# Attention scores of two heads' layouts: a contraction over a head's own partitions in place of masked keys over all 128

## The chip, the cores and the metric

The kernel runs on one core of one Trainium2 chip. The metric is the device time of one execution in microseconds (us). The kernel is one launch; everything is float32.

## The reference, cut to what matters

A trunk of two layers over 512 tokens of width 1024. Each layer has a combined projection into four mixers (three recurrent ones and one sparse attention, DSA), a memory cross-attention, and an expert retrieval (PEER) that gathers rows of two large tables. The change touches the scores of the sparse attention, those of its indexer, and those of the cross-attention:

```python
# DSA: 4 heads of 64 share one key of 64; the indexer has 8 heads of 32 and one key of 32
score = einsum("bths,bth->bts", relu(einsum("bthd,bsd->bths", iqb, ik)), iwb)
_, idx = top_k(score, 128)                 # the keys that each query may look at
s = einsum("bthd,btkd->bhtk", qb, kg) * DSA_HEAD_DIM ** -0.5
# memory cross-attention: 4 heads of 64, each with its own key, 256 memory tokens
s = einsum("bthd,bshd->bhts", q, k) * MEM_HEAD_DIM ** -0.5
```

## The kernel before, in words

Tokens are worked in four tiles of 128 (`NT = 4`, index `c`). The layer loop runs twice over the same code. Each stage is a block in which every engine has its own hand-written order of instructions, with semaphore waits between them; a block ends for all engines together.

`project_and_attend` runs the input projection on TensorE as a fixed list of units `u` (eight matmuls each, lines 420 and 423) and puts pieces of the sparse attention between them. After unit 11 the queries, the key (twice side by side, `kd2`) and the index key (four times side by side, `ik4`) are transposed (line 335), so that features lie on partitions: a query tile holds two heads of 64 (or four index heads of 32) one under the other, and the key stands on partitions 0 to 63 and again on 64 to 127 (the index key four times). Since a matmul contracts over all 128 partitions, VectorE makes masked copies of the keys: two of the key (`km`, line 567) and four of the index key (`ikm`, line 569), each zero outside one head's partitions.

`DSA_TILE = (12, 18, 24, 31)` says after which unit the scores of tile `c` are issued: heads 0 and 1 after unit `first`, heads 2 and 3 one unit later (`scores`, line 358, one matmul a head). The head's probabilities are transposed one unit after (`transpose`, line 370) and weighed one after that (`weigh`, line 380). The eight index scores of the next tile (`index`, line 345) come in two groups of four, two and three units after `first`. Scores and index scores write two PSUM banks in turn, so that the third of a group waits until ScalarE has taken the first away (line 435). The index scores feed VectorE's sum over heads (line 508) and the search of the 128 best keys (lines 513 and 514), after which the tile's scores get their bias (line 582).

`cross_attention` does the same for the memory: transposes (lines 1444 and 1447), masked copies of the keys (`km`, line 1517, two instructions) on VectorE beside two query copies on ScalarE (line 1488), and then a loop over 16 pairs of tile and head. In it TensorE issues `score(n)` (line 1411), `transpose(n - 2)` (line 1420) and `weigh(n - 3)` (line 1430). `score(0)` to `score(2)` stand side by side; every later one stands alone between the others.

A float32 matmul shows as two TensorE instructions in the trace.

`gla`, which is not changed, is drawn on for its order on TensorE: twelve matmul instructions of shape 128x512 (line 1240) in turn with groups whose outputs take only 32 of the array's columns (line 1269: at two column places, line 1277: at four).

Of the kernel before, what the change touches and what calls it, by code (L numbers as in the profile page):

```python
# [21 lines left out]
ALU = mybir.AluOpType  # L22
# [3 lines left out]
P = 128  # L26
D, T, L = 1024, 512, 2
# [5 lines left out]
MEM = 256  # L33
# [173 lines left out]
def bc(ap, axis, n):  # L207

    shape = list(ap.shape)
    shape.insert(axis, n)  # L210
    return ap.unsqueeze(axis).broadcast_to(shape)
# [78 lines left out]
def project_and_attend(K, l, hT, tmp):  # L290
# [5 lines left out]
    nc = K.nc  # L296
# [7 lines left out]
    iq = K.at(M_IQ, 2, T)  # L304
# [2 lines left out]
    ssq, rinv = tmp(NT, 6), tmp(NT, 6)  # L307
    kd2, ik4 = tmp(NT, P), tmp(NT, P)
    taps = K.at(tmp.p - 2 * T, 2, T)
    qf, km, ikm = tmp(2, T), tmp(2, T), tmp(4, T)  # L310
    iw = tmp(NT, 8)
    score, work, rl = tmp(T), tmp(T), tmp(2, T)
    m8, mb, sb = tmp(8), tmp(T), tmp(2, T)
    mx, den, rden = tmp(2), tmp(16), tmp(16)
    ident = K.con("ident")
    hm64, hm32 = K.con("hm64"), K.con("hm32")
    h4 = lambda a: a.rearrange("p (h d) -> p h d", h=H)
    q_tm, k_tm, ik_tm = tm[:, :, TM_Q:TM_Q + 256], tm[:, :, TM_K:TM_K + 64], tm[:, :, TM_IK:TM_IK + 32]
    v_tm = tm[:, :, TM_DV:TM_DV + 64]
    PAIR, PT, PV = PROJECT_BANKS, PROJECT_BANKS + 2, PROJECT_BANKS + 4  # L320

    with nc.Block() as block:
        @block.sync
        def _(sp):
            for n in range(NSLOT, len(SEGS)):
                sp.wait_ge(K.pe_done, K.mark("pe", ("segment", n - NSLOT)))
                load_segment(K, sp, l, n)
# [10 lines left out]
        def index(pe, p, n):  # L338
            c, h = n // 8, n % 8
            if h < 2:  # L340
                pe.wait_ge(K.dve_done, K.mark("dve", ("dsa biased", 4 * (c - 1) + 2 + h)))
            else:
                pe.wait_ge(K.act_done, K.mark("act", ("dsa relu", n - 2)))
            w = (c + 1) * P
            p.inc(nc.tensor.matmul(K.ps[:, PAIR + n % 2, 0:w], iq[:, h // 4, c * P:(c + 1) * P], ikm[:, h % 4, 0:w],
                                   start=True, stop=True), ("dsa index", n))

        def scores(pe, p, n):
            c, h = n // H, n % H
            if n < 2:  # L350
                pe.wait_ge(K.act_done, K.mark("act", "dsa q"))
                pe.wait_ge(K.dve_done, K.mark("dve", "dsa keys"))
            elif h < 2 and c:
                pe.wait_ge(K.act_done, K.mark("act", ("dsa relu", 8 * c + 6 + h)))
            else:
                pe.wait_ge(K.dve_done, K.mark("dve", ("dsa biased", n - 2)))
            w = (c + 1) * P
            p.inc(nc.tensor.matmul(K.ps[:, PAIR + n % 2, 0:w], qf[:, h // 2, c * P:(c + 1) * P], km[:, h % 2, 0:w],
                                   start=True, stop=True), ("dsa scores", n))

        def transpose(pe, p, n):
# [173 lines left out]
        def outputs(dve, v, c):  # L535
            n = 4 * c
            dve.wait_ge(K.act_done, K.mark("act", ("dsa exp", n + 3)))
            v.link(nc.vector.reciprocal(rden[:, n:n + 4], den[:, n:n + 4]))
            dve.wait_ge(K.pe_done, K.mark("pe", ("dsa pv", n + 3)))
            v.inc(nc.vector.tensor_tensor(h4(y[:, c, 768:D]), h4(K.ps[:, PV, 0:256]), bc(rden[:, n:n + 4], 2, HD), ALU.mult), ("dsa y", c))  # L540

        @block.vector
        def _(dve):
            v = Steps(K, "dve", dve)
            v.inc(nc.vector.memset(ci[:, :, 0:3], 0.0))
            dve.wait_ge(K.act_done, K.mark("act", "dsa squares"))
            for c in range(NT):
                v.inc(nc.vector.tensor_reduce(ssq[:, c, 0:5], sq[:, c, 0:320].rearrange("p (h d) -> p h d", d=HD), AX.X, ALU.add))
                v.inc(nc.vector.tensor_reduce(ssq[:, c, 5:6], sq[:, c, 320:352], AX.X, ALU.add))
            v.own()  # L550
            v.inc(nc.vector.tensor_scalar(ssq[:, :, 0:5], ssq[:, :, 0:5], 1.0 / HD, EPS, ALU.mult, ALU.add))
            v.link(nc.vector.tensor_scalar(ssq[:, :, 5:6], ssq[:, :, 5:6], 1.0 / 32, EPS, ALU.mult, ALU.add), "dsa mean")
            dve.wait_ge(K.act_done, K.mark("act", "dsa root"))
            v.link(nc.vector.reciprocal(rinv.rearrange("p a b -> p (a b)"), rinv.rearrange("p a b -> p (a b)")))
            for c in range(NT):
                v.inc(nc.vector.tensor_tensor(h4(q_tm[:, c, :]), h4(q_tm[:, c, :]), bc(rinv[:, c, 0:4], 2, HD), ALU.mult))
                v.inc(nc.vector.scalar_tensor_tensor(k_tm[:, c, :], k_tm[:, c, :], rinv[:, c, 4:5], K.par("k_norm"), ALU.mult, ALU.mult))
                v.inc(nc.vector.scalar_tensor_tensor(ik_tm[:, c, :], ik_tm[:, c, :], rinv[:, c, 5:6], K.par("ik_norm"), ALU.mult, ALU.mult))
            v.own()
            for c in range(NT):  # L560
                v.inc(nc.vector.tensor_tensor(h4(q_tm[:, c, :]), h4(q_tm[:, c, :]), bc(K.par("q_norm"), 1, H), ALU.mult))
                v.inc(nc.vector.tensor_copy(kd2[:, c, :].rearrange("p (r d) -> p r d", r=2), bc(k_tm[:, c, :], 1, 2)))
                v.inc(nc.vector.tensor_copy(ik4[:, c, :].rearrange("p (r d) -> p r d", r=4), bc(ik_tm[:, c, :], 1, 4)))
            v.inc(nc.vector.tensor_scalar(iw, tm[:, :, TM_IW:TM_IW + 8], 8 ** -0.5 * 32 ** -0.5, None, ALU.mult), "dsa rows")
            dve.wait_ge(K.pe_done, K.mark("pe", "dsa transposes"))
            for j in range(2):
                v.inc(nc.vector.tensor_scalar(km[:, j, :], K.ps[:, PAIR + 2, :], hm64[:, j:j + 1], None, ALU.mult))
            for j in range(4):
                v.inc(nc.vector.tensor_scalar(ikm[:, j, :], K.ps[:, PAIR + 3, :], hm32[:, j:j + 1], None, ALU.mult), "dsa keys")
            v.own()  # L570
            for c in range(NT):
                w = (c + 1) * P
                if c:
                    best_keys(dve, v, c)
                    outputs(dve, v, c - 1)
                else:
                    v.link(nc.vector.tensor_copy(mb[:, 0:P], K.con("valid")))
                for n in range(4 * c, 4 * c + 4):
                    dve.wait_ge(K.pe_done, K.mark("pe", ("dsa scores", n)))
                    if n >= 2:  # L580
                        dve.wait_ge(K.act_done, K.mark("act", ("dsa exp", n - 2)))
                    v.link(nc.vector.scalar_tensor_tensor(sb[:, n % 2, 0:w], K.ps[:, PAIR + n % 2, 0:w], HD ** -0.5, mb[:, 0:w],
                                                          ALU.mult, ALU.add), ("dsa biased", n))
                    v.inc(nc.vector.tensor_reduce(mx[:, n % 2:n % 2 + 1], sb[:, n % 2, 0:w], AX.X, ALU.max, negate=True),
                          ("dsa max", n))
                convolve(dve, v, c)
            outputs(dve, v, NT - 1)
            convolve(dve, v, NT)
# [795 lines left out]
def cross_attention(K, l, hT, kv, tmp):  # L1384

    nc = K.nc
    x = K.at(M_X, NT, D)
# [1 line left out]
    wo = K.at(M_XW + 6144, 2, D)  # L1389
    qkv, sq = kv.qkv, kv.sq  # L1390
    ssq, rinv = tmp(24), tmp(24)
    qf, kf, km = tmp(2, T), tmp(2, MEM), tmp(2, 2, MEM)
    mx, den, rden = tmp(4), tmp(16), tmp(16)
    tmp = Temps(K, M_Y, M_XW)
    pr, pt = tmp(4, MEM), tmp(2, MEM)
    o, of = tmp(NT, 256), tmp(2, T)
    ident, hm64 = K.con("ident"), K.con("hm64")
    hd = lambda a: a.rearrange("p c (h d) -> p (c h) d", h=H)
    with nc.Block() as block:
        @block.sync  # L1400
# [6 lines left out]
        def score(pe, p, n):  # L1407
            c, h = n // H, n % H
            if n >= 4:
                pe.wait_ge(K.act_done, K.mark("act", ("x exp", n - 4)))  # L1410
            p.inc(nc.tensor.matmul(K.ps[:, n % 4, 0:MEM], qf[:, h // 2, c * P:(c + 1) * P], km[:, h // 2, h % 2, :],
                                   start=True, stop=True), ("x scores", n))

        def transpose(pe, p, n):
# [20 lines left out]
        def _(pe):  # L1435
# [15 lines left out]
            for n in range(19):  # L1451
                if n < 16:
                    score(pe, p, n)
                if 2 <= n < 18:
                    transpose(pe, p, n - 2)
                if n >= 3:
                    weigh(pe, p, n - 3)
# [46 lines left out]
        def _(dve):  # L1504
            v = Steps(K, "dve", dve)
# [7 lines left out]
                                                 ALU.mult, ALU.mult))  # L1513
            v.inc(nc.vector.tensor_tensor(hd(qkv[:, 4:6, :]), hd(qkv[:, 4:6, :]), bc(K.par("xk_norm"), 1, 8), ALU.mult), "x normed")
            dve.wait_ge(K.pe_done, K.mark("pe", "x transposes"))
            for j in range(2):
                v.inc(nc.vector.tensor_scalar(km[:, :, j, :], K.ps[:, 2, :].rearrange("p (i n) -> p i n", i=2), hm64[:, j:j + 1], None,
                                              ALU.mult), "x keys")
            for c in range(NT + 1):
                for n in range(4 * c, 4 * c + 4 if c < NT else 0):  # L1520
                    dve.wait_ge(K.pe_done, K.mark("pe", ("x scores", n)))
# [5 lines left out]
                n = 4 * c - 4  # L1527
# [430 lines left out]
```

## Time and profile before

| | |
|---|---|
| median of 3 runs | 4031.66 us (4027.0 to 4036.56) |
| span of the profiled execution, first to last instruction | 4023.5 us |
| instructions | 40343 |
| TensorE busy | 3170.5 us (79%) |
| VectorE busy | 2566.6 us (64%) |
| ScalarE busy | 1044.5 us (26%) |
| GpSimd busy | 2011.4 us (50%) |
| moved by DMA | 1138.90 MB, mean 283 GB/s |

The time is that of the whole execution; for the profiled one only the span is given. The shares of busy time are means over stages with different limits, so they don't say what a stage waits for.

### The profile page before, as it was taken

What the parts mean: (1) busy time and instruction counts of PE and PEld (TensorE: products, weight loads), DVE (VectorE), ACT (ScalarE), POOL (GpSimd) and SP (SyncE); (2) the same over time, 40 slices, a digit from 0 to 9 for tenths busy, and PEclk for the clock granted to TensorE, in tenths of its full rate; (3) what the DMA queues carried; (4) which work ended last, traced back from release to release, by engine and by line L of the source; (5) the groups of instructions that cost most, each with busy time, mean ns of one, the idle gap of its engine ahead of it and who ended that gap; (6) DMA issues with size and microseconds to landing.
All of it is one profiled execution on the core that took longest, in us unless ns stands there. A gap on an engine that the chain in (4) does not pass through costs nothing. (4 is left out here: it accounts for less than half of the span.)

```text
span 4023.5 us, 40343 instructions
## 1 busy us (share of the span) xinstructions
PE 3170.5 (79%) x10524; PEld 1743.6 (43%) x10524; DVE 2566.6 (64%) x6022; ACT 1044.5 (26%) x2258; POOL 2011.4 (50%) x2052
## 2 busy tenths in 40 slices
PE   7988775787878787887889787758787877878787
PEld 5648453333334333333355484533343333334333
DVE  1755735677676767677527457356767677776765
ACT  2341222222222222222223413222222222222222
POOL 0000002777777777777600000037777777777775
PEclk9988887888988888888999888878888898889888
DMA  3100122999999999999821001239999999999998
GB/s 128 53 0 1 42 105 91 408 407 408 407 404 409 409 407 409 409 409 407 356 98 46 1 1 42 105 138 408 409 409 409 402 409 409 407 407 409 407 408 330
DMA packets 312005, 1138.90 MB, mean 283 GB/s; under 512 B 33520, under 2 KB 39664, under 8 KB 308720
## 3 DMA queue, kind: packets, MB, share of 16 engines
q0 software_dynamic: 294912, 1073.87, 67.2%
q1 hardware_dynamic: 17008, 63.92, 4.3%
q8 instruction: 50, 0.82, 0.1%
q14 instruction: 35, 0.29, 0.0%
HBM read 1135.56 MB, written 2.10 MB: 283 GB/s over the span
## 5 line engine op out<-in xcount | busy, mean ns | idle before, releaser
L1830 PE MATMUL ps<-arena 128*128 128x512 f32 x4096 | 1948.9, 631 | 594.1 <-ACT arena L1788 594.1
L1747 POOL DMA_INDIRECT arena<-in_peer_u,arena x1024 | 1030.9, 1007 | 1670.2 <-issue 977.7
L1721 DVE SCALAR_TENSOR_TENSOR arena<-arena 128x1024 f32<-128x1024 f32 x1024 | 1253.5, 1226 | 675.8 <-DMA arena<-in_peer_u,arena 630.7
L1830 PEld LDWEIGHTS ps<-arena 128*128 128x128 f32 x4096 | 815.1, 203 | 1614.9 <-issue 1573.9
L1754 POOL DMA_INDIRECT arena<-in_peer_v,arena x1024 | 980.3, 957 | 312.4 <-issue 291.4
L1788 ACT ACTIVATE arena<-arena 128x128 f32<-128x128 f32 x1024 | 391.2, 400 | 1180.6 <-PE ps L1830 1151.0
L420 PE MATMUL ps<-arena 128*128 128x512 f32 x448 | 196.8, 596 | 4.4 <-PEq L223 4.4
L1783 ACT ACTIVATE arena<-arena 128x16 f32<-128x16 f32 x64 | 13.9, 218 | 698.0 <-DVE arena L1721 698.0
L423 PE MATMUL ps<-arena 128*128 128x212 f32 (+3 forms) x768 | 165.5, 371 | 0.0
L423 PEld LDWEIGHTS ps<-arena 128*128 128x128 f32 x768 | 142.9, 190 | 21.7 <-issue 5.1
L1653 PEld LDWEIGHTS ps<-arena 128*128 128x128 f32 x1088 | 135.0, 196 | 34.2 <-issue 34.1
L1653 PE MATMUL ps<-arena 128*128 (+1 forms) x1088 | 135.9, 279 | 2.5 <-ACT arena L1669 2.5
L420 PEld LDWEIGHTS ps<-arena 128*128 128x128 f32 x448 | 85.1, 190 | 110.6 <-issue 110.0
L1240 PE MATMUL ps<-arena 128*128 128x512 f32 x192 | 89.6, 619 | 1.4 <-ACT arena L1215 1.4
L1781 ACT ACT_TABLE_LOAD x64 | 82.1, 1283 | 10.6 <-DVE arena L1710 8.8
L1721 DVE DVE_READ_ACCUMULATOR arena<-arena 128x1 f32 x1024 | 84.5, 83 | 0.0
L1783 ACT ACT_TABLE_LOAD x64 | 82.1, 1283 | 1.1
L270 PE MATMUL ps<-arena 128*128 128x128 f32 x160 | 26.4, 338 | 54.9 <-DVE arena L250 54.8
L1016 PE MATMUL ps<-arena 128*128 128x128 f32 x384 | 69.4, 275 | 0.0
L1003 PE MATMUL ps<-arena 128*128 128x128 f32 x448 | 57.6, 292 | 7.6 <-DVE arena L895 7.6
L1015 PE MATMUL ps<-arena 128*128 128x128 f32 x320 | 61.9, 275 | 0.0
L1082 ACT ACTIVATE arena<-ps 128x512 f32<-128x512 f32 x48 | 28.7, 599 | 122.1 <-PE ps L1003 122.1
(367 smaller groups left out, 3048.5 us busy)
## 6 DMA issues: line engine op xcount, KB each, us to landing
arena<-in_w_in SPq DMA_DIRECT2D x18, 1024.0 KB, 4.7
arena<-in_peer_u,arena POOLq DMA_INDIRECT x1024, 6.6
arena<-in_peer_v,arena POOLq DMA_INDIRECT x1024, 6.7
arena<-in_w_out SPq DMA_DIRECT2D x2, 4096.0 KB, 13.4
arena<-in_peer_wq SPq DMA_DIRECT2D x2, 4096.0 KB, 13.6
arena<-in_w_in SPq DMA_DIRECT2D x4, 848.0 KB, 9.7
arena<-in_w_in SPq DMA_DIRECT2D x2, 1120.0 KB, 5.1
arena<-in_w_in SPq DMA_DIRECT2D x2, 1040.0 KB, 5.5
```

The lines of the kernel that those rows point to most:

```text
L420: last = nc.tensor.matmul(K.ps[0:m, b, :], ws[:, k, j * P:j * P + m], hT[:, k, :], start=(k == 0), stop=(k == ND - 1))
L423: last = nc.tensor.matmul(K.ps[:, b, 0:w], hT[:, k, j * P:(j + 1) * P], ws[:, k, :], start=(k == 0), stop=(k == ND - 1))
L1016: last = nc.tensor.matmul(K.ps[:, bank + 1, place], p1[:, m, :], tt[:, m, :], start=True, stop=True)
L1240: last = nc.tensor.matmul(K.ps[:, 6 + u % 2, :], yt[:, i, c * P:(c + 1) * P], w[:, k, half * 512:(half + 1) * 512], start=(i == 0), stop=( ...
L1653: last = nc.tensor.matmul(K.ps[:, 2 + par, 0:P], ht[:, k, :], w[:, k, bass.ds(head * P, P)], start=(k == 0), stop=(k == ND - 1))
L1721: nc.vector.scalar_tensor_tensor(ub[g % RING_U], ub[g % RING_U], 1.0, row(h3, c), ALU.mult, ALU.mult, accum_out=dots[:, k:k + 1]).then_inc ...
L1747: pool.indirect_dma_start(ub[g % RING_U], None, K.dram["peer_u"], bass.IndirectOffsetOnAxis(idx[par][:, k:k + 1], 0)).then_inc(K.u_arrived ...
L1754: pool.indirect_dma_start(vb[g % RING_V], None, K.dram["peer_v"], bass.IndirectOffsetOnAxis(idx[par][:, k:k + 1], 0)).then_inc(K.v_arrived ...
L1781: nc.scalar.activation(ex[par], gate[par], ACT.Exp, bias=negm[par], accum_out=den[par]).then_inc(K.soft_done, 1)
L1783: nc.scalar.activation(gl, dots, ACT.Gelu_apprx_tanh).then_inc(K.gelu_done, 1)
L1788: nc.scalar.activation(diag[k % 4], ident, ACT.Copy, scale=coef[par][:, k:k + 1]).then_inc(K.diag_done, 1)
L1830: done = nc.tensor.matmul(K.ps[:, n, :], diag[k % 4], vb[g % RING_V][:, n * 512:(n + 1) * 512], start=False, stop=True, skip_group_check=True)
```

## The change

The masked copies go. The transposed keys are copied once as they are (`kf` and `ikf` in the sparse attention, `kf` in the cross-attention), and each score matmul reads 64 partitions (32 for the indexer) of queries and keys: those of its own head.

```diff
-    qf, km, ikm = tmp(2, T), tmp(2, T), tmp(4, T)
+    qf, kf, ikf = tmp(2, T), tmp(T), tmp(T)
...
-            p.inc(nc.tensor.matmul(K.ps[:, PAIR + n % 2, 0:w], iq[:, h // 4, c * P:(c + 1) * P], ikm[:, h % 4, 0:w],
+            p.inc(nc.tensor.matmul(K.ps[:, PAIR + n % 2, 0:w], iq[32 * (h % 4):32 * (h % 4) + 32, h // 4, c * P:(c + 1) * P], ikf[32 * (h % 4):32 * (h % 4) + 32, 0:w],
...
-            p.inc(nc.tensor.matmul(K.ps[:, PAIR + n % 2, 0:w], qf[:, h // 2, c * P:(c + 1) * P], km[:, h % 2, 0:w],
+            p.inc(nc.tensor.matmul(K.ps[:, PAIR + n % 2, 0:w], qf[64 * (h % 2):64 * (h % 2) + 64, h // 2, c * P:(c + 1) * P], kf[64 * (h % 2):64 * (h % 2) + 64, 0:w],
...
-            for j in range(2):
-                v.inc(nc.vector.tensor_scalar(km[:, j, :], K.ps[:, PAIR + 2, :], hm64[:, j:j + 1], None, ALU.mult))
-            for j in range(4):
-                v.inc(nc.vector.tensor_scalar(ikm[:, j, :], K.ps[:, PAIR + 3, :], hm32[:, j:j + 1], None, ALU.mult), "dsa keys")
+            v.inc(nc.vector.tensor_copy(kf, K.ps[:, PAIR + 2, :]))
+            v.inc(nc.vector.tensor_copy(ikf, K.ps[:, PAIR + 3, :]), "dsa keys")
...
-    qf, kf, km = tmp(2, T), tmp(2, MEM), tmp(2, 2, MEM)
+    qf, kf = tmp(2, T), tmp(2, MEM)
...
-            p.inc(nc.tensor.matmul(K.ps[:, n % 4, 0:MEM], qf[:, h // 2, c * P:(c + 1) * P], km[:, h // 2, h % 2, :],
+            p.inc(nc.tensor.matmul(K.ps[:, n % 4, 0:MEM], qf[64 * (h % 2):64 * (h % 2) + 64, h // 2, c * P:(c + 1) * P], kf[64 * (h % 2):64 * (h % 2) + 64, h // 2, :],
...
-            for j in range(2):
-                v.inc(nc.vector.tensor_scalar(km[:, :, j, :], K.ps[:, 2, :].rearrange("p (i n) -> p i n", i=2), hm64[:, j:j + 1], None,
-                                              ALU.mult), "x keys")
+            v.inc(nc.vector.tensor_copy(kf, K.ps[:, 2, :].rearrange("p (i n) -> p i n", i=2)), "x keys")
```

The work buffers behind the keys move to lower addresses, as the keys take less room. Nothing else of the program changes.

## Rows read from the trace of the kernel before

**Rows 1.** Busy time by stage; then TensorE's granted clock, DMA share, GB/s
```profile
35.00:263.00 228.00, 220.88 (x824) 143.18 (x824) 127.92 (x302) 65.35 (x134) 0.00 (x0) 0.99 0.12 43
...
654.00:2020.00 1366.00, 1057.81 (x2750) 498.48 (x2750) 957.64 (x2381) 330.11 (x766) 1006.09 (x1024) 0.87 0.99 394
```

**Rows 2.** Timeline, 90 to 96 us: start, duration, then engine, line, shapes
```profile
90.04 3.69 PE L423 MATMUL ps<-arena 128*128 128x260 f32 x16
...
90.25 1.41 DVE L567 TENSOR_SCALAR arena<-ps,arena 128x512 f32<-128x512 f32 x2 [2.07 <-PE ps L335]
91.57 2.72 DVE L569 TENSOR_SCALAR arena<-ps,arena 128x512 f32<-128x512 f32 x4
...
94.44 0.68 PE L358 MATMUL ps<-arena 128*128 128x128 f32 x4 [0.71 <-DVE arena L569]
```

**Rows 3.** Timelines of TensorE, ScalarE and VectorE, 606 to 612 us
```profile
609.55 2.90 PE L1411 MATMUL ps<-arena 128*128 128x256 f32 x6 [1.59 <-DVE arena L1517]
...
607.99 1.09 ACT L1488 ACTIVATE arena<-ps 128x512 f32<-128x512 f32 x2 [6.98 <-PE ps L1447]
...
607.99 1.41 DVE L1517 TENSOR_SCALAR arena<-ps,arena 128x512 f32<-128x512 f32 x2 [2.92 <-PE ps L1447]
```

**Rows 4.** Groups by shape, both layers: busy us, mean ns, idle before
```profile
L358 PE MATMUL ps<-arena 128*128 128x128 f32 x16 | 2.6, 284 | 1.4 <-DVE arena L569 1.4
...
L1349 DVE COPY arena<-ps 128x512 f32<-128x512 f32 x2 | 1.4, 692 | 2.0 <-PE ps L1328 2.0
...
L1277 PEld LDWEIGHTS ps<-arena 128*32 128x32 f32 x384 | 12.7, 127 | 11.7 <-DVE arena L1142 5.7 <-issue 3.0 <-DVE arena L1169 3.0
...
L358 PEld LDWEIGHTS ps<-arena 128*128 128x128 f32 x64 | 11.8, 208 | 7.3 <-issue 4.1 <-ACT arena L495 2.2
```

**Rows 5.** Timeline of TensorE: one projection unit pair, and part of `gla`
```profile
111.33 13.92 PE L420 MATMUL ps<-arena 128*128 128x512 f32 x32
...
471.53 1.07 PE L1269 MATMUL ps<-arena 128*32 128x128 f32 x16
472.54 5.42 PE L1240 MATMUL ps<-arena 128*128 128x512 f32 x12
477.88 1.09 PE L1277 MATMUL ps<-arena 128*32 128x128 f32 x32
478.90 5.42 PE L1240 MATMUL ps<-arena 128*128 128x512 f32 x12
```

**Rows 6.** Timeline of TensorE, one turn of the cross-attention loop
```profile
614.33 0.65 PE L1411 MATMUL ps<-arena 128*128 128x256 f32 x2
614.82 0.38 PE L1420 MATMUL ps<-arena 128*128 128x128 f32 x2
615.07 0.66 PE L1430 MATMUL ps<-arena 128*128 128x64 f32 x4
615.57 0.65 PE L1411 MATMUL ps<-arena 128*128 128x256 f32 x2
```

**Rows 7.** Timeline of TensorE around the scores of tile 2
```profile
167.38 1.45 PE L358 MATMUL ps<-arena 128*128 128x384 f32 x4
...
175.34 0.55 PE L370 MATMUL ps<-arena 128*128 128x128 f32 x3 [3.04 <-ACT arena L442]
...
176.95 2.77 PE L358 MATMUL ps<-arena 128*128 128x384 f32 x4
```

**Rows 8.** Two stretches as in rows 1: after tile 2's wait; cross-attention loop
```profile
176.90:179.70 2.80, 2.80 (x7) 1.59 (x6) 1.11 (x2) 0.63 (x3) 0.00 (x0) 0.50 0.00 0
...
609.50:631.00 21.50, 21.10 (x120) 16.85 (x121) 8.50 (x23) 14.06 (x48) 0.00 (x0) 0.91 0.00 1
```

**Rows 9.** Index scores: timeline of TensorE, and the group that empties them
```profile
103.29 2.20 PE L345 MATMUL ps<-arena 128*128 128x256 f32 x8
...
185.18 3.70 PE L345 MATMUL ps<-arena 128*128 128x512 f32 x8
...
L435 ACT ACTIVATE arena<-ps 128x512 f32<-128x512 f32 x16 | 9.6, 598 | 7.8 <-PE ps L345 7.8
```

More of the change, by code:

```diff
@@ L315, in project_and_attend @@
     ident = K.con("ident")
-    hm64, hm32 = K.con("hm64"), K.con("hm32")
     h4 = lambda a: a.rearrange("p (h d) -> p h d", h=H)
@@ L1396, in cross_attention @@
     o, of = tmp(NT, 256), tmp(2, T)
-    ident, hm64 = K.con("ident"), K.con("hm64")
+    ident = K.con("ident")
     hd = lambda a: a.rearrange("p c (h d) -> p (c h) d", h=H)
```

## The prediction, made before the changed kernel was run

> **What bounds the kernel now.** I read the table by stage first. Two thirds of the time is PEER, 1366 us in the layer shown and as much in the other, with the DMA engines at 0.99 of the time [rows 1]: the table rows set its length, the change issues nothing there, and I give it no term. The sparse attention lies in the projection stage, where TensorE is busy 220.88 of 228 us, so TensorE's own stream is the path, and each microsecond put into it or taken out moves everything behind it [rows 1]. The timelines and the waits then show the few places where TensorE stands. Before the first scores it waits 0.71 us for the masked keys [rows 2], 1.4 us over both layers [rows 4]. In tile 2 it waits 3.04 us for a chain that starts with VectorE's search of the best keys [rows 7]. The cross-attention loop is TensorE's too: a turn takes 615.57 - 614.33 = 1.24 us, its three parts follow one another without a gap, and TensorE is busy 21.10 of 21.50 us [rows 6, 8].
>
> **What is removed: VectorE's copies.** In the sparse attention six instructions of 0.70 us become two. A plain copy out of PSUM of that size takes 0.692 us [rows 4], so the keys are there about 1.4 us after 90.25, at 91.6 in place of 94.3; unit 12 keeps TensorE until 93.73 [rows 2]. The wait of 0.71 us is gone whole, and the rest of VectorE's 2.7 us buys nothing, since the next thing it does waits for TensorE's scores. In the cross-attention two instructions (1.41 us) become one (0.69), and the queries' copies on ScalarE, 1.09 us from the same start, are last in their place [rows 3]: 0.3 us. Sum: **-1.0 us a layer**. Bounds: no gain at all, and -1.0, for more than these waits isn't there.
>
> **What is changed: 56 score matmuls a layer** (16 scores and 24 index scores in the sparse attention, 16 in the cross-attention) go to 64 or 32 rows of the array. Their columns, and so their own streaming time, stay. No row of this trace shows a score on part of the rows. The nearest rows are those of `gla`, where matmuls use part of the array's columns [rows 5]. They show two things.
>
> *Going to another division of the array and back costs time.* From 472.54 to 478.90 there are 6.36 us. Twelve 128x512 instructions stream 12 x 0.430 = 5.16 us (0.430 from the 32 of line 420: 13.92 less the last one's overhang of 0.6, over 31). The 32 small ones at four places stream 32 x 0.107 / 4 = 0.85 (0.107 is a quarter of 0.430, as 128 is of 512). What is left, 6.36 - 5.16 - 0.85 = 0.35 us, is one excursion. The group at two places gives the same: 472.54 - 471.53 - 16 x 0.107 / 2 = 0.15 for the way back alone. Ordinary changes from line to line cost some 0.03. So **0.32 us** for an excursion.
>
> *Matmuls in different parts run together*: the 32 at four places take 1.09 us, in which one after another they would need 3.4 [rows 5].
>
> I count excursions. Sparse attention: per tile two pairs of scores, and two groups of four index scores for three of the tiles, 8 + 6 = 14 a layer. One of them, the first pair of tile 2, lies ahead of the 3.04 us wait and is swallowed by it [rows 7]. 13 x 0.32 = **+4.2 us**. Cross-attention: scores 0 to 2 together and 13 alone, 14. Here today's turn already holds overhead at these boundaries: from line 1411 to 1420 are 0.49 us for 0.43 of streaming, and line 1430 takes 0.12 for each instruction of 64 columns, which stream in 0.05 [rows 6]; I take off these 0.13, less the ordinary 0.03 already counted, and get 0.22. 14 x 0.22 = **+3.1 us**.
>
> The two scores of a pair go to different halves of the rows and different banks. If they run together as in [rows 5], a pair takes half its streaming: 0.21, 0.43, 0.64 and 0.85 us less for widths 128 to 512, twice each, 4.3 in all, less the 0.64 in front of the wait: **-3.6 us**. Index scores gain less. The third waits until ScalarE has emptied the first bank (0.598 us at width 512), the fourth for the second. At 512 today's four stream 3.4 us and take 3.70; side by side: 0.85 + 0.17 until both have landed, ScalarE free of the first at 1.65 and the second at 2.25, the fourth done at about 3.3, 0.27 less. At 256, where 1.7 us of streaming already take 2.20, ScalarE sets the pace and 0.05 is left; 0.15 between [rows 9]. Two groups each: **-0.9 us**.
>
> Sum of a layer: -1.0 + 4.2 + 3.1 - 3.6 - 0.9 = +1.8 us, about **+4 us** for two, on the span of 4023.5. The median of the runs is 8.2 us above that span; on it I put the same difference: **4036 us**.
>
> Bounds of the two unknown prices. An excursion can cost nothing; and it can cost 0.08 more than in `gla`, for here 128 columns of weights are loaded (0.208 us) and there 32 (0.127) [rows 4]: 27 x 0.08 = +2.2 a layer. The pairs can gain nothing; they can also gain half, if only the second instruction of one overlaps the first of the other, and the sum is then 2 x (1.8 + 2.2) = +8. I take the values of `gla`, the only rows that show a divided array.
>
> The row shows 0.35 us between different divisions. The Trainium skill, "TensorEngine Tiling (Array Packing)", section "Key Properties", says the same of rows as of columns: changing the tiling mode, not just the tile, drains TensorE. That rule speaks against this change, as every score now stands between full-array work; by it the excursions cost something, by the other reading of the unchanged column count they cost nothing and the sum would be as in the fourth case below.
>
> **The cases.**
>
> A. Excursions cost as in `gla` and pairs overlap: +4, from -1 to +9 us. For it: both are seen in one kernel, in float32. Against: seen on columns, not rows. Chance 0.42.
>
> B. Excursions cost, pairs don't overlap, for instance because the two instructions of a float32 matmul block the way. 2 x (-1.0 + 4.2 + 3.1) = +13, with the dearer weights up to +17: 4044 to 4049, slower. This is the rival on the other side. It decides from some 0.45 us an excursion, or from 0.32 on if the overlap is missing. Chance 0.20.
>
> C. The change does nothing to TensorE: rows cost as before, alone or in pairs, and only the waits go: -2 us, 4030. For it: columns stay the same. Chance 0.12.
>
> D. Excursions are free and pairs overlap: 2 x (-1.0 - 4.5) = -11 us, 4021, faster. Chance 0.16.
>
> The Trainium skill, "TensorE: Matmul & The Clock Gate", Part 3, gives 3.07x for four row tiles of 32 beside one another; it would favour A and D over B and C, and the row of `gla` (1.09 against 3.4 us) is of that size.
>
> E. The cross-attention loop loses its clock. It runs at a granted 0.91, after a wait of 1.59 us; after the wait in tile 2 the clock stood at 0.50 (1.2 in place of 2.4 GHz) and four instructions took 2.77 in place of 1.45 us [rows 3, 7, 8]. If the gaps of 0.22 us a turn held it there, 0.85 us of streaming a turn would double: 16 x 0.85 x 2 layers = +27 on top, 4060. Against: once it runs, the loop has no wait that long. Chance 0.10.
>
> **How the numbers follow.** About 0.2% (8 us) is what a measurement here can tell from no change. Faster: nearly all of D, 0.15. Slower: B, E and the upper end of A, 0.33. Within: the rest, 0.52. The range goes from D to the upper end of B, 4021 to 4049, and leaves out E and the lower part of D. A's own range is 4031 to 4041.
>
> **What would show it.** Line 358 of tile 0 starts 0.7 us earlier, with no wait for the keys. Between the last 128x280 instruction of a unit and line 358, and from 358 to the next unit, 0.1 to 0.2 us appear each time. The four instructions of a pair at width 512 take about 1.0 us, not 1.9. A turn of the cross-attention loop takes 1.46 us in place of 1.24. PEER keeps its 1366 us a layer. The prediction is wrong if rows are divided without a price, if pairs run one after another, or if the clock in the loop falls to half.

## The result and the profile after

| | before | after |
|---|---|---|
| median | 4029.98 us (4 runs, 4027.0 to 4036.56) | 4064.69 us (4 runs, 4062.96 to 4070.89) |
| ratio | | 1.0082, 95% interval 1.0067 to 1.0096 |
| span of the profiled execution | 4023.5 us | 4061.4 us |
| VectorE busy | 2566.6 us | 2557.7 us |
| TensorE busy | 3170.5 us | 3201.4 us |

The change makes the kernel 0.8% slower, some 35 us, outside the range of the prediction. Line numbers after the change are one lower in the sparse attention (358 is 357, 420 is 419, 423 is 422, 345 is 344) and three lower in the cross-attention (1411 is 1408, 1420 is 1417, 1430 is 1427, 1467 is 1464); later ones are three to five lower.

The masked keys did what was expected of them. The timeline of TensorE after the change, at the place of [rows 2]:

```profile
87.39 3.69 PE L422 MATMUL ps<-arena 128*128 128x260 f32 x16
91.01 0.49 PE L357 MATMUL ps<-arena 64*128 64x128 f32 x4
91.43 3.79 PE L422 MATMUL ps<-arena 128*128 128x260 f32 x16
```

Line 357 follows unit 12 without a wait: the 0.71 us are gone. The pair of scores takes 0.42 us up to the next unit. Its two scores ran side by side, since one after another they would stream 0.43 us alone. Pairs of width 256, 384 and 512 take 0.63, 0.85 and 1.06 us: each 128 columns add 0.21, half of what they add one after another.

The time went into the cross-attention. TensorE's timeline of its loop after the change; the first line is the three scores that stand together, the others one turn, as in [rows 6]:

```profile
606.59 2.07 PE L1408 MATMUL ps<-arena 64*128 64x256 f32 x6 [1.18 <-ACT arena L1485]
...
612.05 1.22 PE L1408 MATMUL ps<-arena 64*128 64x256 f32 x2
613.20 0.69 PE L1417 MATMUL ps<-arena 128*128 128x128 f32 x2
613.68 0.95 PE L1427 MATMUL ps<-arena 128*128 128x64 f32 x4
614.56 1.22 PE L1408 MATMUL ps<-arena 64*128 64x256 f32 x2
```

A turn takes 614.56 - 612.05 = 2.51 us, twice the 1.24 of before. The clock says why. The loop in both kernels, busy time as in rows 1 (the number after GpSimd's `0.00 (x0)` is the granted clock); before:

```profile
609.55:632.89 23.34, 22.32 (x128) 17.77 (x128) 8.93 (x24) 14.39 (x49) 0.00 (x0) 0.92 0.00 1
```

after, layer 1 and layer 2:

```profile
606.59:646.06 39.47, 38.63 (x128) 27.34 (x128) 8.83 (x24) 14.66 (x49) 0.00 (x0) 0.50 0.00 1
2627.24:2666.74 39.50, 38.65 (x129) 27.36 (x129) 8.83 (x24) 14.68 (x49) 0.00 (x0) 0.50 0.00 1
```

Both kernels enter the loop at half clock, after a wait of 7 us ahead of the transposes. Before, it rises to full after 4.0 us (the transpose at 613.52 takes 0.38 us for the 0.64 of the one at 612.24); after the change it stays at 0.50 (1.2 GHz) to the end, though TensorE shows as busy for 38.63 of 39.47 us. What follows the loop starts at half clock too. Before (transposes of the output, output projection, first transpose of PEER):

```profile
632.89 1.10 PE L1461 MATMUL ps<-arena 128*128 128x128 f32 x8 [0.59 <-DVE arena L1531]
635.16 14.00 PE L1467 MATMUL ps<-arena 128*128 128x512 f32 x32 [1.18 <-ACT arena L1501]
654.50 1.97 PE L1645 MATMUL ps<-arena 128*128 128x128 f32 x8 [5.33 <-DVE arena L1707]
```

and after:

```profile
646.06 1.97 PE L1458 MATMUL ps<-arena 128*128 128x128 f32 x8 [0.59 <-DVE arena L1526]
649.21 17.01 PE L1464 MATMUL ps<-arena 128*128 128x512 f32 x32 [1.18 <-ACT arena L1498]
671.55 1.97 PE L1640 MATMUL ps<-arena 128*128 128x128 f32 x8 [5.33 <-DVE arena L1702]
```

The sum of a layer: loop 39.47 - 23.34 = +16.1; from its end to PEER 25.5 - 21.6 = +3.9; ahead of it -0.4 (the missing copy). That is 19.6 us, and 39.2 in two layers, of a difference in span of 37.9. The rest of the kernel is 1.3 us shorter in sum, but not by the sparse attention. From unit 12 to the unit behind the first pair of tile 3 it takes 1.7 us more in each layer (in layer 1 90.04 to 226.29 before, 87.39 to 225.34 after), of which the last pair gives 0.4 back. Against this, unit 12 of layer 1 starts 2.65 us sooner (87.39 for 90.04), behind work that the change doesn't touch: that is a difference between two executions.

In the sparse attention gains and losses stand side by side. TensorE's timeline around the first pair of tile 3, before:

```profile
197.05 27.68 PE L420 MATMUL ps<-arena 128*128 128x512 f32 x64
224.57 1.88 PE L358 MATMUL ps<-arena 128*128 128x512 f32 x4
226.29 7.04 PE L420 MATMUL ps<-arena 128*128 128x512 f32 x16
```

After the change: the second half of the index scores of width 384 and the unit behind them, index scores of 512, and the same pair of scores of 512:

```profile
138.57 1.29 PE L344 MATMUL ps<-arena 32*128 32x384 f32 x4 [0.57 <-ACT arena L434]
139.79 5.74 PE L422 MATMUL ps<-arena 128*128 128x280 f32 x16
...
184.91 1.13 PE L344 MATMUL ps<-arena 32*128 32x512 f32 x4
186.72 1.61 PE L344 MATMUL ps<-arena 32*128 32x512 f32 x4 [0.68 <-ACT arena L434]
188.26 3.73 PE L422 MATMUL ps<-arena 128*128 128x256 f32 x16
...
196.56 27.79 PE L419 MATMUL ps<-arena 128*128 128x512 f32 x64
224.28 1.13 PE L357 MATMUL ps<-arena 64*128 64x512 f32 x4
225.34 7.15 PE L419 MATMUL ps<-arena 128*128 128x512 f32 x16
```

The pair at the bottom takes 1.06 us to the next unit, against 1.72 before (224.57 to 226.29). Its streaming side by side is 0.86, which leaves 0.20. That is not yet the whole excursion: the pair itself starts later and the unit behind it shows 7.15 us for 7.04. From the start of one unit to the start of the next, as the prediction counted it in `gla`, there are 225.34 - 196.56 = 28.78 us; the 64 instructions of line 419 take 27.52 (224.57 - 197.05 before) and the pair streams 0.86. So **an excursion costs 0.40 us at full clock**. The second pair gives the same: from the transposes ahead of it to the end of the unit behind it, 9.48 us before (233.17 to 242.65) and 9.02 after (232.32 to 241.34), 0.46 less, which is 0.86 less streaming and 0.40 more for the excursion.

A group of index scores of 512 takes 188.26 - 184.91 = 3.35 us, of which 0.68 is a wait for ScalarE; before it was 3.54. What lies around it takes this back: from one weighing group to the next, group and unit together, it is 8.96 us (182.88 to 191.84) and was 8.95 (183.23 to 192.18). And the unit after the first 384 group takes 5.74 us where the same sixteen instructions took 3.95: a spell at half clock, in both layers. Behind the second pair of tile 2, which starts at half clock before and after, the clock comes back later as well: that unit shows 5.20 us for 3.88, which more than takes back what the pair gained (2.77 to 1.65).

### The profile page after: what moved, and what is told of

Read it like the earlier page. It is cut to its first block and busy times, and to the rows that moved or that the text cites. A ratio compares the mean times of both kernels' runs of the same rounds, so it can differ in the third digit from the quotient of the medians.

```text
span 4061.4 us, 40333 instructions
## 1 busy us (share of the span) xinstructions
PE 3201.4 (79%) x10524; PEld 1751.5 (43%) x10524; DVE 2557.7 (63%) x6012; ACT 1041.5 (26%) x2258; POOL 2010.8 (50%) x2052
```

## The experiments

Each is timed against the kernel before on the same chip; ratios are of medians with 95% intervals. The theory: the cross-attention loop can't keep the full clock with these scores. What was open was whether the excursions or the half-used rows do it, and whether the state at the loop's entry decides.

**Only the cross-attention's part (x_only).**

```diff
# cross_attention as changed; project_and_attend as before
```

> Only the cross-attention part of the change. Theory (the loop loses its clock): the whole loss is here, some +39 us (the two layers' difference between the transposes of the cross-attention and those of PEER is 19.6 us each in the traces), turn of the loop 2.51 us, granted clock about half. Rival (the loss is in the sparse attention's excursions): a few us at most.

Measured: 4073.37 against 4034.75 us, ratio 1.0098 (1.0082 to 1.0115), +39 us. The loop takes 39.53 us at a granted 0.50 in both layers. The whole loss is here.

**Only the sparse attention's part (dsa_only).**

```diff
# project_and_attend as changed; cross_attention as before
```

> Only the sparse attention's part. Theory: within 3 us of before (the projection stage of layer 2 is 1.35 us longer after the change, that of layer 1 0.4 shorter). The prediction's own terms gave -1.0 us a layer for it, -2 in all. Rival (excursions are the loss): +10 us or more.

Measured: 4034.84 against 4034.75 us, ratio 0.9997 (0.9987 to 1.0007). Nothing to tell from no change, within some 5 us either way; the rival, +10 us or more, is out. The profiled execution is the slowest of its twelve (4026.56 to 4046.09) and shows more half clock than the whole change does: 5.02 us for the unit behind the first 512 group, where it took 3.73 there.

**An excursion ahead of each whole-row score (x_excursion).**

```diff
+            nc.tensor.matmul(K.ps[:, n % 4, 256:320], qf[0:64, h // 2, c * P:(c + 1) * P], km[0:64, h // 2, 0, 0:64], start=True, stop=True)
             p.inc(nc.tensor.matmul(K.ps[:, n % 4, 0:MEM], qf[:, h // 2, c * P:(c + 1) * P], km[:, h // 2, h % 2, :],
```

> The kernel before, its scores masked and over all 128 rows, with one small extra matmul (64 rows, 64 columns, result unused) ahead of each score. Theory 'the gaps of the excursions take the clock': the loop falls to half clock, a turn takes 2.4 us or more, +35 us. Theory 'scores on half the rows take the clock': it stays at full clock, a turn takes 1.24 + 0.22 + 0.1 = 1.6 us, +11 us.

Measured: 4086.38 us, ratio 1.012 (1.010 to 1.0139), +52 us. The loop by stretch, and a turn of it:

```profile
609.34:657.27 47.93, 47.34 (x160) 38.02 (x160) 8.92 (x24) 14.47 (x49) 0.00 (x0) 0.50 0.00 1
```

```profile
620.92 0.69 PE L1411 MATMUL ps<-arena 64*128 64x64 f32 x2
621.54 1.22 PE L1413 MATMUL ps<-arena 128*128 128x256 f32 x2
...
623.86 0.69 PE L1411 MATMUL ps<-arena 64*128 64x64 f32 x2
```

Every score is whole again, and the clock is still 0.50 from end to end; a turn takes 2.94 us. One small matmul on 64 rows a turn is enough. No run put a matmul of the same size over all 128 rows in its place, so that the division does it, and not the two added instructions, isn't shown here; in the change itself the loop has as many instructions as before (x128 in both).

**No excursion, half the rows (x_all_half).** Transposes and weighing contract over half of what they should, and odd heads use the even head's features.

```diff
-...matmul(K.ps[:, n % 4, 0:MEM], qf[64 * (h % 2):64 * (h % 2) + 64, ...], kf[64 * (h % 2):64 * (h % 2) + 64, h // 2, :],
+...matmul(K.ps[:, n % 4, 0:MEM], qf[0:64, ...], kf[0:64, h // 2, :],
-...transpose(..., pr[:, n % 4, k * P:(k + 1) * P], ident)
+...matmul(..., pr[0:64, n % 4, k * P:(k + 1) * P], ident[0:64, :], start=True, stop=True)
-...matmul(..., pt[:, n % 2, k * P:(k + 1) * P], qkv[:, 6 + k, h * HD:(h + 1) * HD], ...)
+...matmul(..., pt[0:64, n % 2, k * P:(k + 1) * P], qkv[0:64, 6 + k, h * HD:(h + 1) * HD], ...)
```

> The changed cross-attention with every matmul of the loop on rows 0 to 63, so that no excursion is left; transposes and weighing leave half of their contraction out, and odd heads use the even head's rows. Theory 'gaps': full clock, turn 1.24 us, at or below the time of before. Theory 'half the rows': half clock, turn 2.2 to 2.5 us, +30 us.

Measured: 4077.53 us, ratio 1.0099 (1.0081 to 1.0117), +43 us. The loop, and part of a turn:

```profile
610.30:652.10 41.80, 41.21 (x160) 37.98 (x161) 8.93 (x24) 14.91 (x49) 0.00 (x0) 0.50 0.00 1
```

```profile
616.32 1.17 PE L1411 MATMUL ps<-arena 64*128 64x256 f32 x2
617.28 1.06 PE L1420 MATMUL ps<-arena 64*128 64x128 f32 x4
618.13 0.95 PE L1430 MATMUL ps<-arena 64*128 64x64 f32 x4
618.88 1.17 PE L1411 MATMUL ps<-arena 64*128 64x256 f32 x2
```

Nothing leaves the half-array division inside the loop, and the clock stays at 0.50. So the two theories aren't rivals: each of the two loops, whole scores with excursions and half rows without, stays down. A plain matmul stands here for each transpose and takes twice its instructions (four in place of two), so the turn of 2.56 us isn't comparable with 2.51. As to the clock, the added instructions (x160 for x128) are a difference to the changed loop that no run took out.

**Entered at full clock (x_warm).**

```diff
+            for _ in range(7):
+                nc.tensor.matmul(K.ps[:, 3, :], wq[:, 0, 0:P], hT[:, 0, :], start=True, stop=True)
             pe.wait_ge(K.dve_done, K.mark("dve", "x normed"))
```

> The changed cross-attention with seven unused full-array matmuls in TensorE's wait of 7 us ahead of the transposes, so that the loop is entered at full clock. Theory 'the loop can't raise the clock but would keep it': full clock throughout, turn about 1.46 us, some 2 us above before. Theory 'the loop can't hold the clock': it falls within a few turns, and the time stays some +30 us above before.

Measured: 4067.22 against 4037.41 us, ratio 1.0083 (1.0068 to 1.0098), +30 us. TensorE's timeline from the transposes into the loop:

```profile
604.30 1.10 PE L1446 MATMUL ps<-arena 128*128 128x128 f32 x8 [1.07 <-DVE arena L1516]
...
607.01 1.13 PE L1411 MATMUL ps<-arena 64*128 64x256 f32 x6 [1.18 <-ACT arena L1490]
608.89 0.44 PE L1420 MATMUL ps<-arena 128*128 128x128 f32 x2 [0.75 <-ACT arena L1495]
609.26 1.20 PE L1411 MATMUL ps<-arena 64*128 64x256 f32 x2
610.40 0.69 PE L1420 MATMUL ps<-arena 128*128 128x128 f32 x2
```

The transposes and the first scores run at full clock (1.10 us for what took 1.97). At 609.3, 2.3 us into the loop and after a wait of 0.75 us, it has fallen, and it doesn't return. That the loop is entered at half clock isn't the cause. Which of the two took the clock down, the first scores or the wait of 0.75 us, one can't tell from it: in the next run that wait is 0.25 us.

**The same warm-up on the kernel before (b_warm).**

> The kernel before with the same seven matmuls. The transposes and the first turns, cold before, run at full clock: 1.3 us for the transposes and 1.4 for the first scores a layer, -5 us in all. Rival: the matmuls end late or buy nothing, 0.

Measured: 4032.75 against 4037.41 us, ratio 0.9991 (0.9982 to 1.0). The loop, both layers:

```profile
609.16:631.05 21.89, 20.29 (x128) 16.27 (x129) 8.92 (x24) 14.17 (x49) 0.00 (x0) 1.00 0.00 1
2616.53:2638.43 21.90, 20.26 (x129) 16.25 (x129) 8.93 (x24) 14.17 (x49) 0.00 (x0) 1.00 0.00 1
```

The loop of whole-row scores keeps the full clock and takes 21.89 in place of 23.34 us. This is the control of x_warm: the same entry, other scores. As to time, -4.7 us are what was expected, but the interval reaches 1.0; in layer 2 of the profiled execution the stretch behind the loop runs in part at half clock and takes 24.31 us (2638.43 to 2662.74) in place of 21.61.

**Full-array work added ahead of each score (x_filler).**

```diff
+            nc.tensor.matmul(K.ps[:, n % 4, 256:512], qf[:, h // 2, c * P:(c + 1) * P], kf[:, h // 2, :], start=True, stop=True)
```

> The changed cross-attention with an unused full-array matmul (128 rows, 256 columns) put ahead of every score. If full-array work beside the halves lets the clock rise, a turn takes 1.46 + 0.43 = 1.9 us, less than the 2.51 without it: more work, less time, +21 us against +38. If not, a turn takes 3.4 us and the time is +65.

Measured: 4104.86 us, ratio 1.017 (1.0153 to 1.0188), +67 us.

```profile
607.56:663.98 56.42, 55.83 (x161) 34.84 (x161) 8.92 (x24) 14.89 (x49) 0.00 (x0) 0.50 0.00 0
```

One more full-array matmul a turn doesn't lift the clock.

**Scores two by two (x_pairs).** Half the excursions, and a pair side by side.

```diff
-            for n in range(19):
-                if n < 16:
-                    score(pe, p, n)
...
+            for n in range(0, 20, 2):
+                for i in range(2):
+                    if n < 16:
+                        score(pe, p, n + i)
...
```

> The changed cross-attention with scores issued two by two, so that half the excursions go and a pair runs together. At half clock a turn of one head takes 2.51 less 0.43 (overlap) less 0.15 (half an excursion) = 1.9 us, +20 us. If fewer excursions let the clock rise: 1.1 to 1.2 us a head, about the time of before or below it.

Measured: 4057.09 us, ratio 1.0056 (1.0041 to 1.0071), +20 us. The loop in layer 1 and in layer 2:

```profile
609.65:634.03 24.38, 21.45 (x129) 15.62 (x129) 8.18 (x24) 14.04 (x49) 0.00 (x0) 0.83 0.00 1
2623.44:2654.02 30.58, 29.70 (x128) 23.44 (x128) 8.11 (x24) 14.59 (x49) 0.00 (x0) 0.50 0.00 1
```

The same instructions get the full clock in one layer and never in the other. Where they get it, a head takes 1.34 us, no less than the 1.24 to 1.30 of before; of two heads' 2.67 us, 0.40 is a wait for ScalarE. The profiled execution is the fastest of the four (4050.51 us, mean granted clock 0.873); the other three took 4056.63 to 4059.82 at 0.869 and 0.870, so the layer at full clock is not the usual case.

**The small matmul ahead of every second score only (x_excursion_even).**

> The kernel before with the small 64-row matmul ahead of every second score only, 8 excursions in place of 16. If the number of excursions decides, the loop gets to full clock in at least one layer, as the pairs did: +5 to +20 us. If one kind of matmul on 64 rows in the loop is enough: half clock in both layers, +40 us.

Measured: 4049.75 against 4035.18 us, ratio 1.0032 (1.0022 to 1.0043), +15 us. Layer 1, up to where the clock rises and from there on:

```profile
606.87:617.50 10.63, 10.63 (x33) 8.09 (x34) 2.12 (x5) 4.49 (x14) 0.00 (x0) 0.50 0.00 0
617.50:636.65 19.15, 17.93 (x113) 14.53 (x111) 6.80 (x19) 9.91 (x35) 0.00 (x0) 0.99 0.01 1
```

Half as many excursions, and the clock rises after 10.6 us (in layer 2 after 7.4) where the kernel before needs 4.0. Together with x_excursion it shows that their number matters while scores stay whole. While the clock is still low, this run also shows what a turn with a whole score costs at half clock:

```profile
611.52 1.06 PE L1414 MATMUL ps<-arena 128*128 128x256 f32 x2
612.37 0.63 PE L1423 MATMUL ps<-arena 128*128 128x128 f32 x2
612.80 1.01 PE L1433 MATMUL ps<-arena 128*128 128x64 f32 x4
...
615.79 0.95 PE L1433 MATMUL ps<-arena 128*128 128x64 f32 x4
616.54 1.17 PE L1414 MATMUL ps<-arena 128*128 128x256 f32 x2
```

The score takes 0.85 us, the transposes 0.43, and the weighing, with no small matmul behind it, 0.75: 2.03 us a turn, against 1.24 at full clock and 2.51 in the changed loop.

**Pairs, entered at full clock (x_pairs_warm).**

> The changed cross-attention in pairs, entered at full clock. If half the excursions is what lets the loop hold the clock, it stays at full clock in both layers, a head takes 1.34 us as in the first layer of the run with pairs: within 5 us of before. If its clock falls by chance of where it stands: +10 to +20 us as without the warm entry.

Measured: 4046.16 us, ratio 1.0022 (1.0012 to 1.0032), +11 us, the second of the two outcomes that were expected. In the profiled execution the loop takes 30.13 and 29.01 us:

```profile
606.78:636.91 30.13, 28.75 (x128) 22.86 (x129) 8.01 (x24) 14.58 (x49) 0.00 (x0) 0.54 0.00 1
2627.23:2656.24 29.01, 27.47 (x128) 21.51 (x129) 8.00 (x24) 14.59 (x49) 0.00 (x0) 0.59 0.00 1
```

In this trace pairs don't hold the clock either: it falls behind the first pairs, after a wait of 0.74 us for ScalarE, in both layers. But the profiled execution is the slowest of ten. The fastest took 4033.36 us at a mean granted clock of 0.881, the clock of b_warm, and the others lie between them; so the loop has probably kept its clock in that one, though no trace shows it. A pair loop can go either way, and entering it at full clock doesn't settle which.

**Only the sparse attention's own scores (dsa_scores).** Index scores keep their four masked copies, the cross-attention its two.

```diff
-                v.inc(nc.vector.tensor_scalar(km[:, j, :], K.ps[:, PAIR + 2, :], hm64[:, j:j + 1], None, ALU.mult))
+            v.inc(nc.vector.tensor_copy(kf, K.ps[:, PAIR + 2, :]))
...
-            ... qf[:, h // 2, c * P:(c + 1) * P], km[:, h % 2, 0:w],
+            ... qf[64 * (h % 2):64 * (h % 2) + 64, h // 2, c * P:(c + 1) * P], kf[64 * (h % 2):64 * (h % 2) + 64, 0:w],
```

> Of the whole change only the sparse attention's own scores on 64 rows, in pairs; index scores and cross-attention as before. From the trace after the change, a pair takes 0.13 to 0.66 us less than before with its excursion counted (0.42 against 0.55, 0.63 against 0.86, 1.06 against 1.72), and the wait of 0.71 us for the keys goes: -3 us a layer, -6 in all. Rival (a half-clock spell follows these excursions too): 0.

Measured: 4028.35 against 4035.18 us, ratio 0.9983 (0.9975 to 0.9992), -6.8 us. The stretch with the first 384 group of index scores, in this kernel and then after the change:

```profile
137.00:150.00 13.00, 13.00 (x48) 7.82 (x47) 7.33 (x14) 4.86 (x11) 0.00 (x0) 1.00 0.23 83
```

```profile
137.00:150.00 13.00, 11.85 (x45) 7.36 (x44) 5.48 (x10) 4.62 (x11) 0.00 (x0) 0.87 0.23 82
```

With whole index scores there is no spell at half clock in it. Of the 6.8 us (interval 3 to 10) the profiled execution shows 1.9 in layer 1 and 1.3 in layer 2, from unit 12 to the end of the unit behind tile 3's second pair.

**The same with the warm-up (scores_warm).**

> The same, with the seven unused full-array matmuls ahead of the cross-attention's transposes, masked scores kept there. If both gains are real they add: -6 and -5 us. Rival: the second is eaten in the layer where the clock falls in the loop all the same, as in one of the two layers of the run with these matmuls alone, -8.

Measured: 4020.0 against 4035.18 us, ratio 0.9967 (0.9957 to 0.9978), -15 us. It beats both kernels. The two gains add up to 11.5 us, which lies within the interval (9 to 17).

## Why the prediction was wrong, step by step

- **Where the bound lies: right.** PEER kept its length; from its first transpose to the next layer's projection are 1384.0 us after and 1383.4 before.
- **The masked copies, -1.0 us a layer: right.** The wait of 0.71 us is gone, and the cross-attention's first score comes 0.4 us sooner after its transposes (0.3 expected).
- **Pairs run side by side: right,** to their full size (0.21 us for each 128 columns), as taken over from [rows 5]. The Trainium skill, "TensorE: Matmul & The Clock Gate", Part 3, says that matmuls in different row groups run concurrently; the 1.06 us of a pair of width 512 against 1.72 agree.
- **An excursion costs 0.32 us: too cheap.** At full clock it is 0.40, counted from unit to unit as in `gla`, and so at the upper bound that the prediction gave (0.08 more). The rule of "TensorEngine Tiling (Array Packing)", "Key Properties", in the Trainium skill, that a change of mode drains the engine, agrees in kind. With 13 excursions on the path of the sparse attention this alone is 1.0 us a layer to its cost. It makes a pair of width 128 a loss (0.40 for 0.21 of streaming), one of 256 even, and one of 512 a gain of 0.46.
- **Index scores: the term lacked a spell at half clock.** A group of width 512 comes out even with its excursion, but the unit behind the first 384 group lost 5.74 - 3.95 = 1.8 us a layer. The sparse attention as a whole was put at -1.0 us a layer (-0.7 for the wait, +4.2, -3.6, -0.9) and takes 1.3 more in the trace. By the medians it gains 6.8 us with whole index scores and nothing with divided ones.
- **The cross-attention's turn, 1.46 us: this is the step that failed.** It took 2.51. The prediction counted on the full clock and put its loss at 0.10 (case E) because the loop has no long wait. That argument doesn't hold: the loop has none after the change either, and stays at 0.50. The loss of the clock in case E is what happened. Its reason, gaps of excursions, agrees with x_excursion, but x_all_half shows that a loop without them can stay down too.
- **Case E's number came near in part by luck.** It is the nearest to 4064.69, yet its turn is 1.46 + 0.85 = 2.31 us and not 2.51. The clock's part was about right: a whole turn goes from 1.24 to 2.03 us, 0.79 for 0.85. The excursion was not: 2.51 - 2.03 = 0.48 us at half clock, where 0.22 stood. The case also had no term for what follows: the output transposes and projection start at half clock and take 3.9 us more a layer. The other way, it charged all 16 turns, though the loop before runs its first 4.0 us at half clock as well; so its 3.1 + 13.6 = 16.7 us a layer is near the 16.1 measured. And its sum is off: 27 on top of 4036 is 4063, not 4060.

What stays open: why the pair loop gets its clock back in one layer or execution and not in another; why the clock falls at all in a loop that is busy; and how much of the loss the half rows and how much the excursions make in a loop that has both. The runs show that the changed scores cause the loss (x_only, and b_warm against x_warm), and that a loop of either kind stays at half clock, each of these two with more instructions than the changed one.

## What to carry to other kernels

Dividing the array saves streaming only where matmuls in different parts stand side by side and full-array work around them is long, as in the projection here; a pair of two halves must save more than the 0.40 us of its excursion, here a width above 256. A lone divided matmul in every turn of a tight loop brings no overlap and can cost the clock of the whole loop and of what comes after. A TensorE that shows as 98% busy says nothing about its clock, so the granted clock of each stage belongs in the first look, and a stage that enters cold and only just recovers deserves more than a 0.10. A price that is seen once between long matmuls is not the price in a loop of short ones. And it is read from unit to unit: part of it lies in the start of the divided group and in the unit behind it.

## What the runs showed of the hardware that wasn't expected

- A loop in which TensorE is busy 38.63 of 39.47 us stayed at the lower clock of 1.2 GHz throughout, and fell to it 2.3 us after being entered at 2.4, with a wait of 0.75 us in between.
- One matmul of 64 rows and 64 columns ahead of each whole-row score held the loop at 0.50 for 47.93 us; ahead of every second one, for 10.6 us (7.4 in the other layer).
- Going to 64 of the array's rows and back costs 0.40 us at full clock (28.78 us from unit to unit, 27.52 and 0.86 of them streaming), a little more than the 0.35 that `gla` shows for its columns; in the changed loop at half clock it costs 0.48.
- Seven unused matmuls in a wait took the cross-attention loop from 23.34 to 21.89 us.
